# Cached keys, cached values and w_in laid out by the host in the order of their loads, in a hybrid decoder layer on 8 cores

## The diff under test

The host writes the sampled cached keys as ckt, already gathered and transposed, for each of 16 loads one row of 2048 elements per partition; the cached values as cvt in the same way; and w_in twice, as w_pc (the ten pieces) and w_gt (the eight gate pieces), where each partition's share of a piece is one run of 8192 or 4096 float32. All stay float32 in DRAM and are cast by the load. The eight casts into kscr, kscr itself and its semaphore go; the loads of keys move from SyncE's queue to GpSimd's, as a new event CK.

```diff
@@ order_p
-        if FIRST_MID <= k and (k - FIRST_MID) % 6 == 0 and (k - FIRST_MID) // 6 < 8:
-            ev.append(('PC', (k - FIRST_MID) // 6))
@@ order_a
             ev.append(('SQ', ns))
+            if ns % 2 == 1 and ns // 2 + 2 < 16:
+                ev.append(('CK', ns // 2 + 2))
@@ loads
-            E.dma_start(out=WG[w % 3], in_=w_in_v[:, :, c0:c0 + 256]).then_inc(s_wg[w % 3], 16)
+            E.dma_start(out=WG[w % 3].rearrange("p j c -> p (j c)"), in_=w_gt[w]).then_inc(s_wg[w % 3], 16)
         def load_cache_v(E, qi):
-            cs = slice(256 * (qi // 4), 256 * (qi // 4) + 256)
-            E.dma_start(out=Vc[qi % 2][:, 0:4, :], in_=cv[qi % 4, 1536:2048, cs].rearrange("(i r) c -> i r c", r=4)).then_inc(s_vc[qi % 2], 16)
-            E.dma_start(out=Vc[qi % 2][:, 4:8, :], in_=cv[qi % 4, :, cs].rearrange("(i r) c -> i r c", r=16)[:, 0:4]).then_inc(s_vc[qi % 2], 16)
+            E.dma_start(out=Vc[qi % 2].rearrange("p m c -> p (m c)"), in_=cvt[qi]).then_inc(s_vc[qi % 2], 16)
         def load_cache_kt(E, qi):
-            cs = slice(256 * (qi // 4), 256 * (qi // 4) + 256)
-            E.dma_start_transpose(out=KTq[qi % 2], in_=kscr[qi % 4, :, cs]).then_inc(s_kc[qi % 2], 16)
-        def cast_cache(E, b, part):
...
+            E.dma_start(out=KTq[qi % 2].rearrange("p s t -> p (s t)"), in_=ckt[qi]).then_inc(s_kc[qi % 2], 16)
@@ gpsimd_program
-                    E.dma_start(out=Wst[SLOT[p]], in_=w_in_v[:, :, PIECES[p]:PIECES[p] + 512]).then_inc(s_win[SLOT[p]], 16)
+                    E.dma_start(out=Wst[SLOT[p]].rearrange("p j c -> p (j c)"), in_=w_pc[p]).then_inc(s_win[SLOT[p]], 16)
-                elif ev[0] == 'PC':
-                    cast_cache(E, ev[1] // 2, ev[1] % 2)
                     elif ev[1] == 1:
                         E.wait_ge(s_nat, LAST_OF_P[8] + 1)
+                        load_cache_kt(E, 0)
                         load_cache_v(E, 0)
                         load_gate(E, 2)
                     else:
                         E.wait_ge(s_nat, NT)
+                        load_cache_kt(E, 1)
                         load_cache_v(E, 1)
             for ev in ORDERA:
-                if ev[0] == 'CL':
+                if ev[0] == 'CK':
+                    E.wait_ge(s_qk, SLOT_OF['SQ', 2 * ev[1] - 3] + 1)
+                    load_cache_kt(E, ev[1])
+                elif ev[0] == 'CL':
                     qi = ev[1]
                     E.wait_ge(s_spv, 2 * (qi - 1))
                     load_cache_v(E, qi)
@@ sync_program
-            E.wait_ge(s_pck, 16 * 8)
-            E.wait_ge(s_nat, LAST_OF_P[8] + 1)
-            load_cache_kt(E, 0)
-            E.wait_ge(s_nat, NT)
-            load_cache_kt(E, 1)
@@ host
+def _cache_layout(ck, cv):
+    def keys(a):
+        near = a[:, 1536:2048].reshape(4, 128, 4, 1024).transpose(0, 2, 1, 3)
+        far = a.reshape(4, 128, 16, 1024)[:, :, 0:4].transpose(0, 2, 1, 3)
+        return np.concatenate([near, far], axis=1)
+    k = keys(ck).reshape(4, 1024, 4, 2, 128).transpose(2, 0, 4, 3, 1)
+    v = keys(cv).reshape(4, 8, 128, 4, 256).transpose(3, 0, 2, 1, 4)
+    return np.ascontiguousarray(k).reshape(16, 128, 2048), np.ascontiguousarray(v).reshape(16, 128, 2048)
+def _weight_layout(w_in):
+    def piece(c0, n):
+        return w_in[:, c0:c0 + n].reshape(16, 128, n).transpose(1, 0, 2).reshape(128, 16 * n)
```

More of the change, by code:

```diff
@@ L269, in build_program @@
     x_samp = din("x_samp", [16, D])
-    ck = din("ck", [4, 2048, 1024])
-    cv = din("cv", [4, 2048, 1024])
-    w_in = din("w_in", [D, DIN])
+    ckt = din("ckt", [16, 128, 2 * 1024])
+    cvt = din("cvt", [16, 128, 8 * 256])
+    w_pc = din("w_pc", [10, 128, 16 * 512])
+    w_gt = din("w_gt", [8, 128, 16 * 256])
     w_out = din("w_out", [D, D])
@@ L293, in build_program @@
     vc_samp = dout("vc_samp", [16, 1024])
-    kscr = nc.dram_tensor("kscr", [4, 1024, 1024], BF16, kind="Internal").ap()
     vscr = nc.dram_tensor("vscr", [3072, 8 * 192], BF16, kind="Internal").ap()
-    w_in_v = w_in.rearrange("(j p) c -> p j c", p=128)
     w_out_v = w_out.rearrange("(j p) c -> p j c", p=128)
@@ L496, in build_program @@
         s_wo = sems("wo_in", 16)
-        s_pck = sem("cache_k_cast")
         s_fg = sem("fg_in")
@@ L732, in tensor_program @@
                     E.wait_ge(s_sm, it + 1)
-                    E.wait_ge(s_vc[qi % 2], 32 * (qi // 2 + 1))
+                    E.wait_ge(s_vc[qi % 2], 16 * (qi // 2 + 1))
                     if it >= 1:
@@ L1130, in load_gate @@
         def load_gate(E, w):
-            kind, c = GPIECES[w]
-            c0 = (C_GB if kind == 'b' else C_GA) + 128 * c
-            E.dma_start(out=WG[w % 3], in_=w_in_v[:, :, c0:c0 + 256]).then_inc(s_wg[w % 3], 16)
+            E.dma_start(out=WG[w % 3].rearrange("p j c -> p (j c)"), in_=w_gt[w]).then_inc(s_wg[w % 3], 16)
         def load_cache_v(E, qi):
-            cs = slice(256 * (qi // 4), 256 * (qi // 4) + 256)
-            E.dma_start(out=Vc[qi % 2][:, 0:4, :], in_=cv[qi % 4, 1536:2048, cs].rearrange("(i r) c -> i r c", r=4)).then_inc(s_vc[qi % 2], 16)
-            E.dma_start(out=Vc[qi % 2][:, 4:8, :], in_=cv[qi % 4, :, cs].rearrange("(i r) c -> i r c", r=16)[:, 0:4]).then_inc(s_vc[qi % 2], 16)
+            E.dma_start(out=Vc[qi % 2].rearrange("p m c -> p (m c)"), in_=cvt[qi]).then_inc(s_vc[qi % 2], 16)
         def load_cache_kt(E, qi):
-            cs = slice(256 * (qi // 4), 256 * (qi // 4) + 256)
-            E.dma_start_transpose(out=KTq[qi % 2], in_=kscr[qi % 4, :, cs]).then_inc(s_kc[qi % 2], 16)
-        def cast_cache(E, b, part):
[L1145 to L1148, removed]
+            E.dma_start(out=KTq[qi % 2].rearrange("p s t -> p (s t)"), in_=ckt[qi]).then_inc(s_kc[qi % 2], 16)
         def gpsimd_program(E):
@@ L1310, in sync_program @@
                     load_v(E, ev[1] // 20 + 1, ev[1] % 20 // 8)
-                elif ev[0] == 'CL':
-                    E.wait_ge(s_qk, SLOT_OF['SQ', 2 * ev[1] - 3] + 1)
-                    load_cache_kt(E, ev[1])
             E.wait_ge(s_pv, 160)
@@ L1406, in _static_constants @@
     return ident, ones, masks.reshape(128, -1)
+def _cache_layout(ck, cv):
[9 more added lines that the diff above has]
+        return w_in[:, c0:c0 + n].reshape(16, 128, n).transpose(1, 0, 2).reshape(128, 16 * n)
+    w_pc = np.stack([piece(c0, 512) for c0 in PIECES])
+    w_gt = np.stack([piece((C_GB if kind == 'b' else C_GA) + 128 * c, 256) for kind, c in GPIECES])
+    return np.ascontiguousarray(w_pc), np.ascontiguousarray(w_gt)
 _CACHE = {}
@@ L1417 @@
     cache_v = np.asarray(cache_v, f)
-    w_in2 = np.ascontiguousarray(np.asarray(w_in, f)[0])
+    w_pc, w_gt = _weight_layout(np.asarray(w_in, f)[0])
     w_out2 = np.ascontiguousarray(np.asarray(w_out, f)[0])
@@ L1436 @@
         tab, mt = _host_constants(c)
+        ckt, cvt = _cache_layout(cache_k[0, 4 * c:4 * c + 4].reshape(4, 2048, 1024), cache_v[0, 4 * c:4 * c + 4].reshape(4, 2048, 1024))
         xh = np.zeros((THALO, D), f)
@@ L1446 @@
             x_samp=np.ascontiguousarray(x_sample[4 * c:4 * c + 4].reshape(16, D)),
-            ck=np.ascontiguousarray(cache_k[0, 4 * c:4 * c + 4].reshape(4, 2048, 1024)),
-            cv=np.ascontiguousarray(cache_v[0, 4 * c:4 * c + 4].reshape(4, 2048, 1024)),
-            w_in=w_in2, w_out=w_out2,
+            ckt=ckt, cvt=cvt,
+            w_pc=w_pc, w_gt=w_gt, w_out=w_out2,
             norm_g=np.ascontiguousarray(np.asarray(norm_g, f)[0]),
```

## What the kernel has to compute

```python
z = _rms_norm(x, norm_g) @ w_in                     # w_in: 2048 x 7168
q, k, v, ga, u, vc, gb = jnp.split(z, SPLITS, axis=-1)
q, k = _rope(q, pos), _rope(k, pos)                 # 16 heads x 64
u = jax.nn.gelu(u); vc = _layer_norm(jax.nn.gelu(vc), ln_g, ln_b)
# branch A: patterns (window, dilation) (128,1), (512,4), (2048,16), merged by their denominators
#   prompt: banded blocks; sample: 4 new positions against the cached 2048 keys and values:
idx = wb + jnp.arange(T)[:, None] - jnp.arange(J)[None, :] * d
s = jnp.einsum('bthk,btjhk->bthj', qf, k_all[:, idxc]) * scale
outs.append(jnp.einsum('bthj,btjhk->bthk', softmax(s), v_all[:, idxc]))
# branch B: u * (tril(w_s) @ vc + b_s), chunks of 128 positions, 8 groups x 128 channels
a = o_attn * silu(ga); c = o_chunk * silu(gb)
y = _rms_norm(x + jnp.concatenate([a, c], -1) @ w_out, final_g)
```

## Baseline

| | before |
|---|---|
| time, median of 3 runs (lowest to highest) | 1155.25 us (1153.46 to 1157.43) |
| the profiled execution, span of its slowest core | 1160.0 us (core 0) |
| spans of cores 0 to 7 | 1160.0, 1126.9, 1147.7, 1124.8, 1149.8, 1122.8, 1155.9, 1135.5 us |
| TensorE, VectorE, ScalarE, GpSimd busy | 1025.8, 525.9, 453.8, 235.9 us |
| busy share of the 16 DMA engines, 0 to 60 us | 0.98 |
| granted clock of core 0 and core 5, 380 to 560 us | 0.82 and 0.95 |
| DMA packets; bytes | 167840; 146.12 MB |
| HBM read, written | 165.44 MB, 34.93 MB |
| w_in pieces of 2048 x 512: number, median from issue to landing | 10, 24.1 us |
| w_in pieces of 2048 x 256 (gates) | 8, 15.3 us |
| kscr<-ck, cast to DRAM | 8, 32.2 us |
| arena<-kscr, transposing load | 16, 9.7 us |

### Profiler output for the unedited kernel

How to read it: one execution, slowest core, us unless ns; L and a number is a source line. 1 busy time by engine, 2 the same in 40 slices (tenths; PEclk the granted TensorE clock), 3 DMA queues, 4 the chain that set the end, 5 groups by cost and what they waited for, 6 DMA issues and landing times.

```text
span 1160.0 us, 19351 instructions; the slowest of 8 cores (1122.8 to 1160.0 us)
## 1 busy us (share of the span) xinstructions
PE 1025.8 (88%) x6247; PEld 553.1 (48%) x6320; DVE 525.9 (45%) x909; ACT 453.8 (39%) x791; POOL 235.9 (20%) x248
## 2 busy tenths in 40 slices
PE   1679998999997899999999979887878899979996
PEld 1344444554543343344664445654555666634442
DVE  2565214556663450267316754552524545523333
ACT  2353223444443222444222235653644665621111
POOL 1133102222343460133004410211212121100000
PEclk9989998999998888888899979988988999999998
DMA  9987023576664379500983924999989997524431
GB/s 216 208 192 153 35 95 88 142 168 162 168 191 107 90 127 204 121 1 1 165 137 49 123 37 80 142 131 124 149 107 145 175 160 127 95 107 154 163 135 64
DMA packets 167840, 146.12 MB, mean 126 GB/s; under 512 B 88112, under 2 KB 150832, under 8 KB 162320
## 3 DMA queue, kind: packets, MB, share of 16 engines
q0 software_dynamic: 73936, 55.67, 35.2%
q1 hardware_dynamic: 84528, 75.51, 26.4%
q10 hardware_dynamic: 9280, 13.70, 3.4%
HBM read 165.44 MB, written 34.93 MB: 173 GB/s over the span
## 4 chain that ended last, share of the span: by engine, by line
PE 72%; DMA 12%; issue 6%; ACT 4%; DVE 4%; ACTq 1%; POOL 1%; SPq 0%; DVEq 0%; POOLq 0%
PE ps L637 38%; PE ps L769 11%; DMA arena<-kscr 6%; PE ps L713 6%; DMA arena<-w_in 5%; PE ps L635 5%; PE ps L683 4%; PE ps L700 3%; PE ps L647 1%; PE ps L621 1%; DMA v_own<-arena 1%; ACT arena L869 1%; PE ps L742 1%; ACT arena L899 1%; PE ps L739 0%
## 5 line engine op out<-in xcount | busy, mean ns | idle before, releaser
L637 PE MATMUL ps<-arena 128*128 128x512 bf16 (+1 forms) x2122 | 511.3, 398 | 25.8 <-DMA arena<-w_in 10.7
L637 PEld LDWEIGHTS ps<-arena 128*128 128x128 bf16 (+1 forms) x2176 | 215.2, 101 | 288.0 <-issue 112.5
L1176 POOL TENSOR_TENSOR arena<-arena 128x512 f32<-128x512 f32 (+1 forms) x68 | 100.8, 1483 | 298.3 <-ACT arena L811 296.5
L713 PE MATMUL ps<-arena 128*128 128x344 bf16 (+1 forms) x768 | 152.5, 329 | 4.4 <-issue 1.6
L869 ACT ACTIVATE arena<-ps 128x512 bf16<-128x512 f32 x160 | 93.9, 592 | 109.1 <-PE ps L683 103.0
L769 PE MATMUL ps<-arena 128*128 128x512 bf16 (+1 forms) x565 | 125.2, 382 | 5.9 <-DVE arena L1110 5.4
L1060 DVE TENSOR_TENSOR arena<-arena 128x512 bf16<-128x512 bf16 x160 | 67.5, 424 | 121.1 <-ACT arena L869 120.4
L960 DVE TENSOR_TENSOR arena<-arena 128x256 f32<-128x256 f32 (+1 forms) x68 | 65.6, 965 | 124.7 <-ACT arena L811 124.4
L713 PEld LDWEIGHTS ps<-arena 128*128 128x128 bf16 x768 | 77.6, 104 | 55.3 <-issue 13.3
L683 PE MATMUL ps<-arena 128*128 128x128 bf16 (+2 forms) x288 | 97.2, 423 | 6.3 <-DVE arena L1032 3.7
L798 ACT ACTIVATE arena<-ps 128x512 bf16<-128x512 bf16 (+1 forms) x68 | 39.0, 574 | 155.7 <-PE ps L647 155.7
(11 more groups left out here) (109 smaller groups left out, 907.3 us busy)
## 6 DMA issues: line engine op xcount, KB each, us to landing
arena<-w_in POOLq DMA_DIRECT2D x10, 2048.0 KB, 24.1
arena<-x_halo SPq DMA_DIRECT2D x16, 1024.0 KB, 9.5
arena<-x_own SPq DMA_DIRECT2D x16, 1024.0 KB, 7.6
vscr<-arena ACTq DMA_DIRECT2D x48, 192.0 KB, 6.5
kscr<-ck POOLq DMA_DIRECT2D x8, 1024.0 KB, 32.2
arena<-w_in POOLq DMA_DIRECT2D x8, 1024.0 KB, 15.3
arena<-cv POOLq DMA_DIRECT2D x32, 256.0 KB, 7.2
y_own<-arena SPq DMA_DIRECT2D x8, 1024.0 KB, 4.0
```

The costliest lines, as they stand in the source:

```text
L637: ins = E.matmul(out=nbank(k)[0:nt, :], lhsT=xnT[:, j, t0:t0 + nt], rhs=W[:, j, :], start=(j == 0), stop=(j == 15))
L713: ins = E.matmul(out=gbank(g), lhsT=WG[w % 3][:, j, cs:cs + 128], rhs=xnT[:, j, t0:t0 + nt], start=(j == 0), stop=(j == 15))
L1176: E.tensor_tensor(out=rt_.rearrange("p (h f) -> p h f", h=8)[0:nt], in0=raw_.rearrange("p (h f) -> p h f", h=8)[0:nt], in1=C, op=ALU.mult) ...
```

## Forecast, written ahead of the run

The prediction took TensorE as the bound, busy 1025.8 of 1160.0 us, so only its idle time could be won. It summed 1155.25 - 20.5 (key waits) - 5 (casts) - 7 (start) = 1123 us and predicted 1122 us, 1096 to 1140.

## Timing with the edit

New time over old: 0.985, so faster.

With the change the kernel took 1136.9 us, median of 4 runs (1133.0 to 1140.0), against 1156.3 us before: ratio 0.985, 95% interval 0.981 to 0.988. It is faster by about 19 us where 34 were forecast; the gain is clear of noise, but it is less than 2%. The profiled execution has a span of 1131.4 us. In some executions the cores of a die run at a lower granted clock and take longer: medians count all runs, the ratios leave those out.

A forecast was written before the change was run, and what follows sets the result against it.

The forecast's parts named there:

- The transposing loads: Attention stage: 20.5 us of TensorE waits for keys out of kscr on the slowest core go to nearly nothing.
- The clock: Where TensorE now rests less, the clock may take back 3 us; lighter DMA may give as much.
- The slow even cores gain most; they set the end.: Attention stage: the key wait is 2.1 us on core 5, not among core 1's largest, so even cores gain most.
- The casts of the keys into DRAM: End of K and V projections: without the casts that hung GpSimd 16.9 us in issuing, 5 us are won.
- The start: First two w_in pieces, before TensorE starts in earnest at 66.6 us: 7 us counted from longer runs, 20 us possible.
- Later projections wait little for w_in and gain nothing.: Projections after the start: little waiting for w_in, so no gain counted there.
- The strongest way to the other side: Key loads crowding GpSimd's queue and 32 KB runs holding back x cost more than transposes: 1162 us; slower given 0.02.
- Cost by bytes: w_in loads: gate pieces with half-length runs take 15.3 against 24.1 us, so cost is mostly by bytes; only 7 us counted.

## Review

### Why the prediction was right and where it was wrong

The main cause of the 19 us is the new way of the cached keys, which takes casts and transposing loads away: with keys and values alone changed and w_in left as it was, the kernel took 1119.5 us against 1160.3 us before (ratio 0.967). The new layout of the values was not run apart from that of the keys, but no larger wait of TensorE was for the values before. The w_in half of the change took 17 us of that back (1136.9 us and ratio 0.985 with both), through the length of its DMA packets: with the whole change but each large w_in piece cut into runs of 1 KB as written, still within one contiguous region, the kernel took 1122.4 us.

Point by point:

- The transposing loads. The forecast was that TensorE's 20.5 us of waits for them would go, and that the even cores would gain most. Both came true in the profiled executions. The size was too small: the attention stage of core 0 went from 339.5 to 307.9 us, 31.6 us. A wait counts only the idle time, and TensorE also had a lower granted clock around it (0.69 and 0.62 in the two slices of 10 us that hold the end of a wait of 8.2 us, 0.99 and 1.00 in those beside them), a mean of the chip's levels of 1.2 and 2.4 GHz. Over the stage the clock was 0.92 before and 0.98 after, and the same matmuls were busy for 290.7 and 280.9 us. Idle time and slower matmuls, 20.5 + 9.8 us, are 30.3 of the 31.6 us. Each core that had waited gained more than its wait: 24.8 to 35.1 us against 19.6 to 25.7 us on the even cores, 3.0 to 14.1 us against 2.1 to 7.2 us on cores 3, 5 and 7.
- The clock. The forecast let it take back 3 us where TensorE rests less. It went the other way: with less rest the granted clock rose, and that gave about 10 us on core 0.
- "The slow even cores gain most; they set the end." This read one execution as a property of the cores. In others of the kernel before the odd ones were longer (on another chip cores 0 to 3 took 1134.7, 1149.0, 1121.7 and 1145.5 us in one). The change gained because it took the spread away: all eight cores now need 307 to 308 us for the attention stage, where they needed 309 to 343, and the metric takes the slowest.
- The casts of the keys into DRAM. The forecast counted 5 us, from one wait of TensorE behind GpSimd's 16.9 us stuck in issuing. The mechanism was right and the term too small: with the casts put back where nothing reads them the kernel took 1131.7 us instead of 1119.5, and by ratios and traces they cost 7 to 12 us. The stuck issue came back with them (15.9 us). Eight DMAs over some 200 us also hold up stores and x (a store of v_own landed in 8.7 us beside them and in 2.6 us without); one window of waits shows only the worst spot.
- The start. The forecast was a gain of 7 us since the weight pieces would land sooner. This step failed, with the wrong sign. The first piece did land sooner, 23.7 us after 32.5, but the chain ran over x instead: steady matmuls began at 86 us where they had begun at about 68. The error was to take the DMA that ended last as the only one that mattered, in a stage where the 16 engines are 98% busy and two streams share them. With 16 KB packets of weights beside it, x moved at 49 GB/s in 62 to 75 us, before at 75 GB/s.
- "Later projections wait little for w_in and gain nothing." They lost. In 380 to 545 us TensorE came to wait 11.7 to 17.1 us for ScalarE (before the change 1.7 to 3.9 us on cores 2 to 7), which waited for stores held up behind 16 KB weight packets. With the ten pieces in 1 KB packets that wait was 4.6 us on core 0. From the issue of the fifth w_in piece to that of the eighth it took 142 us with 16 KB packets, 140 us with 4 KB and 132 us with 1 KB, as in the kernel before (131). Not all of these 10 us are shown to be the stores.
- The strongest way to the other side held two things, a crowded GpSimd queue and 32 KB source runs that hold back x. The second happened: it made the change half as good, and with w_in changed alone the kernel was slower than before, 1188.6 us (ratio 1.024). It did not cost more than the transposes did, so the 1162 us did not come. The first did not happen: no wait of TensorE for a key load is left.
- Cost by bytes. A gate piece took 15.3 us and one of twice the bytes 24.1 us, from which the forecast read that longer runs would hardly be cheaper. (15.3 is more than half of 24.1, so the reading was loose.) They are cheaper: a piece's median landing was 24.9, 21.5 and 18.4 us with runs of 1, 4 and 16 KB as written, and the same 55.62 MB of the casting queue took 31.5% of the engines' span with 1 KB and 28.9% with 16 KB. The kernel had no use for it.

The predicted 1122 us is close to what the change gives with 1 KB packets, 1122.4 us, but that is luck: there it is about 10 us from the casts and 30 us in the attention stage, and no gain at the start. The measured 1136.9 us is inside the range of 1096 to 1140 us, near its slow end, and errors of opposite sign brought it there: an attention stage worth 30 us instead of 20.5, casts worth more than 5, and a w_in half that cost 17 us instead of giving 7. The chance of 0.94 for a faster kernel was too high: a ratio of 0.985 is a gain of less than 2%, which is still counted as the same, and the forecast gave that 0.04.

### What to carry to other kernels

Longer contiguous runs make a load cheaper, but on busy DMA engines they also make each of its packets a longer block in front of every other stream. Before merging runs, look at which small, latency-bound loads and stores share the stretch. The four cases here fit the rule to keep the bulk stream's packets no longer than those of its neighbours: beside the 8 KB packets of x, 4 KB packets of weights cost nothing that lasted and 16 KB cost 4 to 6 us; beside stores in packets of 1.5 KB on average, 1 KB cost nothing and 4 KB already 8 us. It was tried on this one kernel only.

Let the host do transposes and gathers of cached data: it took away casts, a round trip through DRAM and transposing loads at once. Price a wait of TensorE at more than its idle time, here at 1.3 to 2 times, since the matmuls around it ran at a lower clock too. When the slowest core sets the time, compare a term of the profile on several cores, and the spans of the cores over several executions: here half of the cores hardly paid it, and which cores were the slow ones changed from one execution to another.

### What the runs showed of the hardware

- Transposing loads out of DRAM cost the cores unequally: with the same instructions they waited 0 to 25.7 us for them and needed 309 to 343 us for the attention stage; with plain loads all eight needed 307 to 308 us. In the profiled execution of the kernel before the even cores waited longest (19.6 to 25.7 us against at most 7.2 us), in that with w_in alone changed cores 3 and 5 waited as well (19.4 and 22.6 us) and core 7 4.7 us. What decides it was not found.
- In 62 to 75 us a 16 KB packet of a casting load held its engine for about 1.7 us against 0.43 us for an 8 KB packet of a plain load, four times as long for twice the bytes written (and four times the bytes read).
- GpSimd was stuck for 15 to 19 us in issuing one of the eight casts from DRAM to DRAM, on every core of all three kernels that have them, and on none without.
- Two neighbouring cores can be granted a lower clock together for a while: in the profiled execution before, cores 0 and 1 had 0.83 in 420 to 579 us, where core 4 had 0.96; with w_in alone changed, cores 4 and 5 had a mean of 0.931 and 0.932 over the whole execution, where the full change has 0.966 and 0.965. What part of the 2.4% by which that kernel is slower this makes was not isolated.
